# A layer norm spread around the routing, the first expert's down weights fetched and split early, and three of its low parts made by GpSimd

### What does this kernel compute?

```python
mixed = concat([group_rms(oa), group_rms(ob), group_rms(om)])
x = layer_norm(DEEPNORM_ALPHA * x + mixed @ w_out, ln1_g, ln1_b)

def grouped_moe(x, w_router, router_bias, w_gate, w_up, w_down):   # 16 experts, hidden 512
    scores = sigmoid(x @ w_router)
    sel = scores + router_bias
    ...                            # the best of 4 groups, then its best 2 experts: idx
    w = take_along_axis(scores, idx); w = w / sum(w)
    for e in range(16):
        h = silu(x @ w_gate[e]) * (x @ w_up[e])
        y = y + combine[:, e:e+1] * (h @ w_down[e])

x = layer_norm(DEEPNORM_ALPHA * x + moe(x), ln2_g, ln2_b)
```

### What does the change do?

Of the second sequence's four row tiles, VectorE finishes 0 and 1 before the routing; tile 2 is centred while the sigmoid runs and finished while the ranks are counted; tile 3 is centred by VectorE and scaled and shifted by TensorE, as a product with a diagonal matrix of the inverse deviation plus the bias row in two parts, and ScalarE copies it out. The routing's constants are made during the projection, and the slot weights after the indices. Expert 0's down units are loaded, rounded and subtracted during the projection; GpSimd makes the low parts of its units 5, 6 and 7; VectorE makes units 0 to 4 and then signals the other seven at once. Expert 1's down units are loaded ahead of its other units. Before the gathered rows' low part VectorE makes one of expert 0's low parts instead of three.

```diff
+        if s == NSEQ - 1:
+            ev.append(("D", s, (KD, KD + 1)))           # schedule(), after prepare(s, 5)
+            if s == NSEQ - 1 and pi == 0:
+                ev.append(("D", s, (KD + 2, KD + 3)))
-    for t in range(UNITS // 2):
+    for t in range(KD // 2):
         ev.append(("H", s, t))
+POOL_LO = 5
...
+        def centre(dve, link, t):
+            for u in R_UNITS[(NSEQ - 1, t)]:
+                dve.wait_ge(t_ready[u % 2], u // 2 + 1)
+            row = x_nat[:, t, :]
+            link(nc.vector.scalar_tensor_tensor(row, row, mvv[:, t, 0:1], ln[:, 0, :], ALU.subtract, ALU.mult))
+        def norm_rest(t):
+            row = x_nat[:, t, :]
+            nc.vector.scalar_tensor_tensor(row, row, rstd[:, NT + t:NT + t + 1], ln[:, 1, :], ALU.mult, ALU.add).then_inc(x1_ready, 1)
...
         def routing(dve, link):
-            for i in range(EG):
-                nc.vector.memset(rev4[:, :, i], float(EG - i))
-            for i in range(TT):
-                nc.vector.memset(thr[:, :, i], float(P * i))
...
+            centre(dve, link, 2)
             dve.wait_ge(sig_done, 2)
...
-            link(nc.vector.tensor_tensor(tmp, E1, sc[:, :, :], ALU.mult))
...
-            link(nc.vector.tensor_tensor(wts[:, 1, :], w_b, w_s, ALU.mult))
+            norm_rest(2)
             dve.wait_ge(rank_done, 1)
...
         def slot_weight_parts(link):
+            link(nc.vector.tensor_tensor(tmp, E1, sc[:, :, :], ALU.mult))
...
+            link(nc.vector.tensor_tensor(wts[:, 1, :], w_b, w_s, ALU.mult))
...
+                if g == NSEQ * NCH - 3:                 # SyncE, between the last weight chunks
+                    u = T_OF_MIXED[("oB", NSEQ - 1, NT - 1)]
+                    sp.wait_ge(t_ready[u % 2], u // 2 + 1)
+                    for w in range(KD, UNITS):
+                        load_unit(0, w)
+                if g == NSEQ * NCH - 2:
+                    sp.wait_ge(biased, 2 * (32 + 16))
+                    for w in range(6):
+                        load_unit(0, w)
...
+            sp.wait_ge(down_lo, KF)
+            for w in range(KD, UNITS):
+                load_unit(1, w)
+            for w in range(KD):
+                sp.wait_ge(unit_lo, UNITS + w + 1)
+                load_unit(1, w)
-            with sp.Fori(1, NE) as e:
+            with sp.Fori(2, NE) as e:
...
+            for w in range(POOL_LO, KD):                # GpSimd, before it waits for the indices
+                pool.wait_ge(unit_hi, w + 1)
+                nc.gpsimd.tensor_tensor(wu[1][:, w, :], raw[:, w, :], wu[0][:, w, :].bitcast(F32), ALU.subtract).then_inc(pool_lo, 1)
             pool.wait_ge(routed, 1)
...
+                    act.wait_ge(ln_psum, 1)             # ScalarE, after the sigmoid
+                    for half in range(2):
+                        ins = nc.scalar.copy(x_nat[:, 3, half * 512:(half + 1) * 512], Cb[half][:, :])
+                    ins.then_inc(norm_turned, 1)
+                elif what == "D":
+                    for w in ev[2]:
+                        act.wait_ge(raw_loaded[w], 16)
+                        nc.scalar.copy(wu[0][:, w, :], raw[:, w, :]).then_inc(down_hi, 1)
...
+                elif what == "D":                       # VectorE
+                    for w in ev[2]:
+                        dve.wait_ge(down_hi, w - KD + 1)
+                        nc.vector.tensor_tensor(wu[1][:, w, :], raw[:, w, :], wu[0][:, w, :].bitcast(F32), ALU.subtract)\
+                            .then_inc(down_lo, 1)
...
+                if first:                               # VectorE, expert(0)
+                    lo_units(0, range(4, POOL_LO))
...
+                if first:
+                    dve.wait_ge(down_lo, KF)
+                    dve.wait_ge(pool_lo, KD - POOL_LO)
+                    nc.vector.memset(seed[:, 10:11], 0.0).then_inc(unit_lo, UNITS - POOL_LO)
+                    slot_weight_sum(dve, link)
...
             slot_weight_parts(link)
-            lo_units(0, range(3))
-            slot_weight_sum(dve, link)
+            lo_units(0, range(1))
             xgT_los(0)
-            lo_units(0, range(3, UNITS))
             expert(0, first=True)
...
+            for half in range(2):                       # TensorE, tile 3, before the ranks
+                cols = slice(half * 512, (half + 1) * 512)
+                nc.tensor.matmul(Cb[half][:, :], lnd, x_nat[:, 3, cols], start=True, stop=False)
+                nc.tensor.matmul(Cb[half][:, :], one_row, bias_hi[:, cols], start=False, stop=False)
+                ins = nc.tensor.matmul(Cb[half][:, :], one_row, bias_lo[:, cols], start=False, stop=True)
+            ins.then_inc(ln_psum, 1)
```

More of the change, by code:

```diff
@@ L376, in build_kernel @@
         woh = probsT[:, :, :].rearrange("p a b -> p (a b)").bitcast(BF16).rearrange("p (a b) -> p a b", a=2 * TT)
+        consts = probsT[:, :, :].rearrange("p a b -> p (a b)")
+        rev4, thr = cut(consts, 0, TT * NG, EG), cut(consts, P, NE, TT)
+        one16, tnum = consts[:, 2 * P:2 * P + NE], consts[:, 2 * P + NE:2 * P + NE + TT]
+        bias_hi, bias_lo, one_row = RX[0:1, 0:D], RX[0:1, D:2 * D], RX[0:1, 2 * D:2 * D + P]
+        lnd = probs[:, 1, 0:P]
         xg = x_nat[:, 0, :]
@@ L426, in build_kernel @@
         x1_ready = sem("x1_ready")
+        bias_rows = sem("bias_rows")
+        root_ready = sem("root_ready")
+        diag_ready = sem("diag_ready")
+        ln_centred = sem("ln_centred")
+        ln_psum = sem("ln_psum")
+        norm_turned = sem("norm_turned")
         x1_stored = sem("x1_stored")
@@ L442, in build_kernel @@
         raw_loaded = [sem(f"raw_loaded{i}") for i in range(UNITS)]
+        down_hi = sem("down_hi")
+        down_lo = sem("down_lo")
+        pool_lo = sem("pool_lo")
         unit_hi = sem("unit_hi")
@@ L597, in group_rstd, with routing_constants @@
             nc.vector.memset(seed[:, 9:10], 0.0).then_inc(norm_ready, 1)
+        def routing_constants(link):
+            for i in range(EG):
+                nc.vector.memset(rev4[:, :, i], float(EG - i))
+            for i in range(TT):
+                nc.vector.memset(thr[:, :, i], float(P * i))
+            nc.vector.memset(one16, 1.0)
+            link(nc.vector.tensor_scalar(tnum, tokf[:, :], tokf[:, 0:1], 1.0 / P, ALU.subtract, ALU.mult))
+            link(nc.vector.tensor_scalar(tnum, tnum, float(TT), None, ALU.subtract))
+        def centre(dve, link, t):
[6 more added lines that the diff above has]
+            nc.vector.scalar_tensor_tensor(row, row, rstd[:, NT + t:NT + t + 1], ln[:, 1, :], ALU.mult, ALU.add).then_inc(x1_ready, 1)
         def routing(dve, link):
@@ L607, in routing @@
             lo_p = rows8[:, 640:640 + SLOTS]
-            rev4 = w16[7]
-            thr = cut(rows8, 384, NE, TT)
-            one16, tnum = rows8[:, 560:576], rows8[:, 624:632]
-            for i in range(EG):
-                nc.vector.memset(rev4[:, :, i], float(EG - i))
-            for i in range(TT):
-                nc.vector.memset(thr[:, :, i], float(P * i))
-            nc.vector.memset(one16, 1.0)
-            link(nc.vector.tensor_scalar(tnum, tokf[:, :], tokf[:, 0:1], 1.0 / P, ALU.subtract, ALU.mult))
-            link(nc.vector.tensor_scalar(tnum, tnum, float(TT), None, ALU.subtract))
+            centre(dve, link, 2)
             dve.wait_ge(sig_done, 2)
@@ L649, in routing @@
             tmp = cut(rows16, 384, TT, NE)
-            w_a, w_b, w_s = w8[2], w8[3], w8[4]
-            link(nc.vector.tensor_tensor(tmp, E1, sc[:, :, :], ALU.mult))
[L652 to L657, removed]
-            link(nc.vector.tensor_tensor(wts[:, 1, :], w_b, w_s, ALU.mult))
+            norm_rest(2)
             dve.wait_ge(rank_done, 1)
@@ L709, in slot_weight_parts @@
         def slot_weight_parts(link):
+            E1, E2 = cut(rows16, 128, TT, NE), cut(rows16, 256, TT, NE)
+            tmp = cut(rows16, 384, TT, NE)
+            w8 = [rows8[:, 256 + 8 * i:256 + 8 * (i + 1)] for i in range(8)]
+            w_a, w_b, w_s = w8[2], w8[3], w8[4]
+            link(nc.vector.tensor_tensor(tmp, E1, sc[:, :, :], ALU.mult))
+            link(nc.vector.tensor_reduce(w_a, tmp, AX.X, ALU.add))
+            link(nc.vector.tensor_tensor(tmp, E2, sc[:, :, :], ALU.mult))
+            link(nc.vector.tensor_reduce(w_b, tmp, AX.X, ALU.add))
+            link(nc.vector.tensor_tensor(w_s, w_a, w_b, ALU.add))
+            link(nc.vector.reciprocal(w_s, w_s))
+            link(nc.vector.tensor_tensor(wts[:, 0, :], w_a, w_s, ALU.mult))
+            link(nc.vector.tensor_tensor(wts[:, 1, :], w_b, w_s, ALU.mult))
             N2 = 2 * TT
@@ L757, in load_chunk @@
                     sp.dma_start(slot, part).then_inc(chunk_loaded[g % 2], 16)
[L759 to L763, removed]
             def load_unit(e, w):
@@ L772, in load_unit @@
                     sp.dma_start(raw[:, w, :], src.rearrange("a p c -> (a p) c")).then_inc(raw_loaded[w], 16)
[L774 to L777, removed]
-                load_unit(0, w)
-            with sp.Fori(1, NE) as e:
```

(66 more changed lines are left out.)

### What did one profiled run look like?

How to read it: one execution, slowest core, us unless ns; L and a number is a source line. 1 busy time by engine, 2 the same in 40 slices (tenths; PEclk the granted TensorE clock), 3 DMA queues, 4 the chain that set the end, 5 groups by cost and what they waited for, 6 DMA issues and landing times.

```text
span 1034.7 us, 15892 instructions
## 1 busy us (share of the span) xinstructions
PE 902.6 (87%) x4927; PEld 739.5 (71%) x4928; DVE 617.3 (60%) x1179; ACT 525.5 (51%) x976; POOL 180.3 (17%) x264
## 2 busy tenths in 40 slices
PE   5898999899989999989926899989999999999900
PEld 5766888677867788877715788878888888888800
DVE  4335643556644554556599899886545666456248
ACT  3343565542435555553353687875644756346212
POOL 4300002010000011000021254422222232222104
PEclk9899999899989999989967999989999999999965
DMA  8731114125422342201756999999868797772254
GB/s 275 129 63 41 42 42 137 48 72 199 116 63 82 122 164 82 96 28 62 265 204 219 377 380 376 369 379 375 261 202 267 238 355 221 215 249 46 55 182 162
DMA packets 111166, 187.73 MB, mean 181 GB/s; under 512 B 22802, under 2 KB 51713, under 8 KB 111121
## 3 DMA queue, kind: packets, MB, share of 16 engines
q1 hardware_dynamic: 97296, 139.48, 38.7%
q0 software_dynamic: 13824, 47.68, 17.4%
HBM read 159.33 MB, written 28.17 MB: 181 GB/s over the span
## 4 chain that ended last, share of the span: by engine, by line
PE 46%; DVE 13%; issue 6%; DMA 3%; ACT 2%; DVEq 1%; ACTq 0%; POOL 0%; POOLq 0%
PE O L1764 10%; PE C L1494 8%; PE C L1496 7%; PE C L1495 7%; DVE split_main L1412 4%; PE O L1675 3%; DMA mixing<-in_w_up 2%; PE S L1529 2%; PE T L1650 2%; PE T L1723 2%; PE S L1730 1%; DVE mixing L1479 1%; PE T L1558 1%; DVE x_nat L1429 1%; DVE x_nat L1402 1%
## 5 line engine op out<-in xcount | busy, mean ns | idle before, releaser
L1412 DVE TENSOR_TENSOR split_main<-mixing,split_main 128x1024 fp32r<-128x1024 f32 x192 | 222.6, 1220 | 37.6 <-ACT split_main L993 34.9
L993 ACT CAST split_main<-mixing 128x1024 fp32r<-128x1024 f32 x192 | 191.6, 1049 | 25.5 <-PE C L1496 11.5
L1494 PE MATMUL C<-split_main,split_aux 128*128 128x512 f32 x368 | 144.0, 391 | 2.6 <-DVE split_aux L1418 2.6
L1496 PE MATMUL C<-split_main,split_aux 128*128 128x512 f32 x368 | 143.8, 391 | 0.0
L1495 PE MATMUL C<-split_main,split_aux 128*128 128x512 f32 x368 | 143.8, 391 | 0.0
L1494 PE MATMUL C<-split_main 128*128 128x512 f32 (+1 forms) x320 | 131.2, 410 | 9.7 <-DVE split_main L1276 6.3
L1764 PE MATMUL O<-split_main,split_aux 128*128 128x512 f32 x552 | 134.8, 400 | 0.7 <-DVE split_aux L1433 0.7
L1495 PE MATMUL C<-split_main 128*128 128x512 f32 (+1 forms) x320 | 122.7, 383 | 0.0
L1496 PE MATMUL C<-split_main 128*128 128x512 f32 (+1 forms) x320 | 121.7, 380 | 0.0
L1764 PEld LDWEIGHTS O<-split_main,split_aux 128*128 128x128 f32 x552 | 101.7, 191 | 25.0 <-DVE split_aux L1433 5.5
L1494 PEld LDWEIGHTS C<-split_main 128*128 128x128 f32 x320 | 63.3, 198 | 29.2 <-issue 11.2
(11 more groups left out here) (284 smaller groups left out, 1414.4 us busy)
## 6 DMA issues: line engine op xcount, KB each, us to landing
mixing<-in_w_gate SPq DMA_DIRECT2D x64, 512.0 KB, 8.1
mixing<-in_w_up SPq DMA_DIRECT2D x64, 512.0 KB, 6.4
mixing<-in_w_down SPq DMA_DIRECT2D x64, 512.0 KB, 8.1
mixing<-in_w_in SPq DMA_DIRECT2D x20, 512.0 KB, 3.8
mixing<-in_w_out SPq DMA_DIRECT2D x16, 512.0 KB, 3.9
mixing<-in_w_mem_kv SPq DMA_DIRECT2D x8, 512.0 KB, 5.5
mixing<-in_w_in SPq DMA_DIRECT2D x16, 256.0 KB, 3.6
x_dram<-x_nat POOLq DMA_DIRECT2D x8, 512.0 KB, 3.0
```

The costliest lines, as they stand in the source:

```text
L993: nc.scalar.copy(wu[0][:, w, :], raw[:, w, :]).then_inc(unit_hi, 1)
L1412: nc.vector.tensor_tensor(wu[1][:, w, :], raw[:, w, :], wu[0][:, w, :].bitcast(F32), ALU.subtract).then_inc(unit_lo, 1)
L1494: ins = nc.tensor.matmul(out_ap, st[0], mvg[0], start=first, stop=False)
L1496: ins = nc.tensor.matmul(out_ap, st[1], mvg[0], start=False, stop=last)
```

### What were the times without the change?

| | |
|---|---|
| median of 3 runs | 1031.74 us (1030.73 to 1036.67) |
| profiled execution, its own time | 1036.42 us |
| its span in the profile | 1034.7 us |
| TensorE busy | 902.6 us (87%) |
| VectorE busy | 617.3 us (60%) |
| ScalarE busy | 525.5 us (51%) |
| GpSimd busy | 180.3 us (17%) |
| TensorE busy from 530 to 550 us | 2.37 of 20 us, granted clock 0.50 |
| VectorE busy from 530 to 550 us | 16.86 of 20 us |
| TensorE busy from 580 to 640 us | 59.52 of 60 us, granted clock 1.00 |

### Did it help?

New time over old: 1.0064, so slower.

The changed kernel takes 1038.72 us (median of 5 runs, 1035.30 to 1043.91) and the kernel before 1032.40 us (5 runs, 1030.73 to 1036.67): ratio 1.0064, 95% interval 1.0038 to 1.0090. It is some 6 us slower.

What follows compares the result with a forecast made beforehand. VectorE's serial work was taken to bound 517 to 573 us, with TensorE mostly waiting; an earlier start (1.7) and a shorter hidden-product wait (2.6) gave 4.3 us, from 1031.74 to about 1027.4 us; predicted 1027, range 1020.5 to 1033.

Steps and rivals of the forecast that it cites:

- The forecast sum: Whole kernel: 1.7 us from an earlier first-expert start plus 2.6 us at the hidden product, 4.3 us gained.
- the strongest rival: Routing: GpSimd's three passes at half speed, or slowing VectorE, make the gather some 8 us late; end near 1036 us.
- Its second form: Routing: GpSimd's three passes slow VectorE's routing, so the gather starts some 8 us late.
- The first matmuls were to start 1.7 us earlier: Ahead of the first expert: VectorE loses 1.28 and 0.80 us; 2.0 us earlier, less about 0.3 for the ranks.
- the forecast was some 4: Routing: the indices come some 4 us earlier, with the slot weights' matmuls still ahead of the transposes.
- That the slot weights' matmuls, not the gather, hold up the transposes: Ahead of the first expert: the moved slot weights' matmuls still precede the gathered rows' transposes, despite earlier indices.
- 2.6 were counted as gained: First expert: fewer low parts on VectorE shorten TensorE's 3.0 us wait for the hidden product by 2.6 us.
- nine low parts there and not fourteen, as forecast: Behind the first expert's start: VectorE has nine low parts left instead of 14, about 5.7 us less.
- the path was named in the forecast: First expert: with fewer low parts, gate and up themselves or ScalarE's high parts end last; 2.6 of 3.0 us gained.
- counted as nothing: Projection: the down units cost VectorE four subtractions while TensorE is the busy engine; no time counted.

### Why was the prediction wrong?

The main cause of the slowdown is that VectorE stands still while GpSimd makes its three low parts. A VectorE operation of 128x16 values in the middle of the routing took 7.29 us instead of 0.17, from 533.01 to 540.30 us, and GpSimd's passes ran from 533.32 to 540.26. With the three low parts given back to VectorE the same operation took 0.29 us, the first expert's matmuls started 7.0 us earlier, and on one chip the time fell from 1042.47 to 1033.79 us (the kernel before: 1032.25; ratios 1.0086 and 1.0022, with intervals that do not meet). With GpSimd's passes put alone into the kernel before, that kernel went from 1030.42 to 1038.66 us (ratio 1.0079, 1.0053 to 1.0104).

Point by point, with every stretch counted from VectorE's first operation on the deviations:

- **The forecast sum had no term for GpSimd's passes during the routing.** This was the step that failed. The reverse case was named as the strongest rival (GpSimd at half speed, or VectorE's routing slowed, the gather some 8 us late and the end near 1036 us) but left out of the sum and of the range, which ended at 1033. Its second form came, with 7.1 us of standstill (7.29 - 0.17); GpSimd kept its speed (6.94 / 3 = 2.3 us a pass), and the gather's index copy came 5.1 us late (38.41 and not 33.27 us) because VectorE's indices did. The trace of before had it to read: in the last stage VectorE's `TENSOR_SCALAR` on 128x4 values took 0.68 us and not 0.17 (as at 1003.37 and 514.80 us, with GpSimd idle) and ended as GpSimd's addition did. VectorE's timeline, then GpSimd's, of the kernel before:

```profile
1017.93 0.68 DVE L1473 BATCH_NORM_STATS2 stats<-mixing 128x6 f32<-128x512 f32 x1
1018.63 0.21 DVE L1474 BATCH_NORM_AGGREGATE mvv<-stats 128x2 f32<-128x12 f32 x1
1018.88 0.68 DVE L1475 TENSOR_SCALAR nv<-mvv 128x4 f32<-128x4 f32 x1
1019.59 0.17 DVE L1183 TENSOR_SCALAR nt_<-nv 128x4 int32<-128x4 int32 x1
...
1014.89 4.63 POOL L966 TENSOR_TENSOR mixing<-mixing,ln 128x1024 f32<-128x1024 f32 x2
```

  GpSimd's two additions end at 1019.52 us and the held operation at 1019.56, while the statistics beside them keep their 0.68 us. The Trainium skill, page "SBUF — State Buffer", section "Who interferes with whom", says that the port pair that GpSimd and VectorE share is an exclusive lock: a VectorE operation with two SBUF inputs contends with a GpSimd operation that reads SBUF, one in a two-port mode, which a cast or a `tensor_scalar` can enter, contends with GpSimd, and whichever is issued second waits for the whole of the other, while `tensor_reduce` does not contend on this chip. The traces agree: beside GpSimd's passes a product with two SBUF inputs took 2.32 us instead of 0.29, a cast 1.89 and a `TENSOR_SCALAR` 2.26 instead of 0.17, and a `TENSOR_REDUCE` inside a pass its usual 0.29; in the changed kernel the wait went over three instructions of GpSimd and not one.

- **The first matmuls were to start 1.7 us earlier, by one normalising pass and the constants that leave the routing.** The two did go, 1.28 + 0.80 = 2.08 us, but VectorE idled 1.93 us ahead of tile 3's centring, until tile 3 had been transposed, and 0.24 us for the ranks. Without GpSimd's passes the first matmuls started at 42.71 us, where they did before: the term was zero. With tile 3 centred behind tile 0 as well, they started at 40.76 us, the indices came 3.8 us earlier than before (29.35 and not 33.15 us; the forecast was some 4), and the kernel (1030.96 us) could not be told from the one before (1030.42 us). That the slot weights' matmuls, not the gather, hold up the transposes was right: in the changed kernel they ended at 556.49 us and the transposes followed at once.

- **Of the 3.0 us that TensorE waits for the hidden product, 2.6 were counted as gained.** The wait did fall, from 3.0 to 0.4 us, but from the first matmul to the transposes it took 64.16 - 49.74 = 14.42 us and not 58.72 - 42.71 = 16.01: 1.6 us gained. In both kernels the transposes wait for VectorE, which makes its product for the hidden layer behind the low parts. It had nine low parts there and not fourteen, as forecast, but stood idle for 2.9 us among them, waiting for ScalarE's high parts, which it did not do before: the path was named in the forecast and priced too low. The rest of the fall in the wait is no gain, since TensorE itself was slower: 12 of its 48 matmuls and not 7 ran at the lower of the clock's two levels (1.2 GHz; 0.63 us or more each and not 0.39), and the granted clock over the 48 was 0.80 and not 0.87. In the changed kernel's second trace it was 8 of 48 and 0.87, TensorE waited 1.4 us, and the gain was the same (14.51 us).

- **The down units' four subtractions in the projection were counted as nothing.** Nearly: from the start of the last exponential to the deviations it took 47.6 us in the two kernels without them and 48.1 to 48.6 us in the six traces with them, 0.5 to 1.0 us.

With measured sizes the sum is: standstill 7.1, start 0.0, hidden product -1.6, projection +0.7, together 6.2 us slower; the time rose by 6.3 us (1032.40 to 1038.72), and by 10.2 us when the changed kernel was timed again. The intervals of the two ratios reach from 3.9 to 11.9 us, so that the first agrees to 0.1 us is luck.

What stays open: the kernel without GpSimd's passes was 1.5 to 4.2 us above the kernel before in two measurements (ratios 1.0039 and 1.0022, the second interval reaching below 1), although its stretch from the last exponential to the hidden product was 0.3 us shorter than before's; and GpSimd's passes alone cost 8 us with 3.2 us in the stretch. In these kernels' runs the mean granted clock was a little lower (0.940 and 0.940 against 0.943), but among the executions of the kernel before, too, the slower ones had the lower clock (1026.40 us at 0.946, 1039.63 at 0.936); no stretch in the traces shows why, and the profiled executions differ by up to 10 us ahead of the change (the deviations start between 507.95 and 517.74 us). Whether fewer passes of GpSimd would hold VectorE for less was not measured. That VectorE's operations themselves could be rebuilt so that they do not wait was not tried.

### What carries over to other kernels?

GpSimd's arithmetic on SBUF is not a free second VectorE: before work is moved to it, look at what VectorE does in the same microseconds, and move it only beside operations that the trace shows running at their usual length there (statistics, reductions), or where VectorE is off the critical path. A serial chain of tiny operations is a bad neighbour, since here one pass of 2.3 us held an operation of 0.17 us for nearly its whole length (2.26 us). When a pass is moved forward in the order, check what still reads the buffer that it overwrites; the wait can equal what the move saves.

### What did the runs show that was not expected?

How long VectorE is held depends on how the two meet. In the changed kernel one operation was issued at 533.01 us, while GpSimd was still issuing a DMA (until 533.31), and was let through only after all three passes, 7.29 us later; with tile 3 centred later, and with the passes put alone into the kernel before, one VectorE operation came through behind each pass, and each stood still for about one pass (1.89 to 2.32 us in all). Without the passes the same operation took 0.29 us and not 0.17, with GpSimd issuing a DMA beside it; but in the changed kernel another `TENSOR_SCALAR` of 128x16, at 531.78 us, took its usual 0.17 beside a DMA issue (531.72 to 532.25), so the runs do not show that the issue is the cause.
